# Four or two staging buffers for the value table in the dense expert sum of a PEER layer

### What is the reference?

```python
def peer(xn, w_query, sub_keys, u_tab, v_tab):
    ...
    gate = jax.nn.softmax(top_s, axis=-1).astype(xn.dtype)
    def block(args):
        xb, eb, gb = args
        u = u_tab[eb]
        act = jax.nn.gelu(jnp.einsum('thkd,td->thk', u, xb), approximate=False)
        return jnp.einsum('thk,thkd->td', gb * act, v_tab[eb])
```

### What was edited?

Before, the values of column c of a group go to a buffer of their own (four buffers, two of them `more_v`), and column c is loaded once the previous group's column c is split. After, column c goes to buffer c mod 2, `more_v` is gone, and the load of a column waits until the column two before it is split. The loads count on two semaphores instead of four.

```diff
         self.acts = acts.rearrange("(g c) p n -> g p c n", g=GROUPS)
-        self.v_t, self.vf = v_t, [vf[:, s, :] for s in range(2)]
-        self.v_in = [sems(f"v_in{s}") for s in range(CPG)]
+        self.v_t, self.vf = v_t, vf
+        self.v_in = [sems(f"v_in{s}") for s in range(2)]
...
     def load_values(self, sp, column, s):
-        sp.dma_start(self.vf[s],
+        sp.dma_start(self.vf[:, s, :],
                      self.v_t[ds(column, 1), :, :].rearrange("a p n -> (a p) n")).then_inc(self.v_in[s], 16)
...
-    more_v = sb(ctx, "more_v", [P, CPG - 2, D], F32)
-    vf = head.vf
-    vf.extend(more_v[:, s, :] for s in range(CPG - 2))
+    vf = buffers[0]
...
                 for c in range(2 if is_first(g) else 0, CPG):
-                    after(sp, v_lo, CPG * g + (c + 1 - CPG))
-                    head.load_values(sp, CPG * g + c, c)
+                    sp.wait_ge(v_lo, CPG * g + (c - 1))
+                    head.load_values(sp, CPG * g + c, c % 2)
...
                     if what == "v":
-                        act.wait_ge(v_in[c], 16 * g + 16)
-                        act.activation(vh[:, par, c, :], vf[c], ACT.Copy).then_inc(v_hi, 1)
+                        act.wait_ge(v_in[c % 2], 2 * 16 * g + (16 * (c // 2) + 16))
+                        act.activation(vh[:, par, c, :], vf[:, c % 2, :], ACT.Copy).then_inc(v_hi, 1)
...
                     pool.wait_ge(v_hi, CPG * g + (c + 1))
-                    pool.tensor_tensor(vl[:, par, c, :], vf[c], vh[:, par, c, :],
+                    pool.tensor_tensor(vl[:, par, c, :], vf[:, c % 2, :], vh[:, par, c, :],
                                        ALU.subtract).then_inc(v_lo, 1)
```

### What did one profiled run look like?

One profiled execution on the slowest core, in us unless ns is written; L12 is line 12 of the kernel. 1 busy time (PEld: TensorE's weight loads), 2 busy tenths in 40 slices (PEclk: granted clock), 3 DMA queues, 4 the chain that ended last, 5 costly groups with the idle time before them and its releaser, 6 DMA issues. The chain is left out here.

```text
span 2919.4 us, 47131 instructions
## 1 busy us (share of the span) xinstructions
PE 2794.6 (96%) x15880; PEld 1530.0 (52%) x15880; DVE 2154.2 (74%) x4204; ACT 1102.1 (38%) x1502; POOL 1685.0 (58%) x1555
## 2 busy tenths in 40 slices
PE   6998999999999999989999999699999999999998
PEld 3444763455566666656666665444444444444443
DVE  3898875211578899989999983567777778777777
ACT  4353434222344444447766663412122122122122
POOL 1333332011233444447766776688888889889884
PEclk9998998999999999999999999899999999999999
DMA  3231012011244555558888889699999999999994
GB/s 122 76 130 40 1 49 104 30 43 42 80 149 149 171 183 198 189 201 308 305 316 324 309 314 316 222 340 331 347 330 336 345 328 354 362 341 350 356 351 174
DMA packets 265183, 657.87 MB, mean 225 GB/s; under 512 B 17520, under 2 KB 116080, under 8 KB 261888
## 3 DMA queue, kind: packets, MB, share of 16 engines
q1 hardware_dynamic: 190928, 387.24, 37.1%
q0 software_dynamic: 74160, 269.52, 26.1%
HBM read 547.11 MB, written 110.10 MB: 225 GB/s over the span
## 5 line engine op out<-in xcount | busy, mean ns | idle before, releaser
L92 POOL TENSOR_TENSOR w_low<-w_ring,w_high 128x1024 f16<-128x1024 f32 x164 | 369.9, 2256 | 893.1 <-ACT w_ring L87 888.8
L1444 PE MATMUL psum<-region_y,w_high 128*128 128x384 f16 x2048 | 669.3, 327 | 7.2 <-POOL w_low L92 5.5
L1445 PE MATMUL psum<-region_y,w_high 128*128 128x384 f16 x2048 | 669.3, 327 | 0.0
L1446 PE MATMUL psum<-region_y,w_low 128*128 128x384 f16 x2048 | 669.2, 327 | 0.0
L1928 PE MATMUL psum<-scores,wh 128*128 128x512 bf16 x1536 | 584.4, 380 | 29.3 <-POOL wl L1976 26.1
L1929 PE MATMUL psum<-vl,wh 128*128 128x512 bf16 x1536 | 584.3, 380 | 0.0
L1930 PE MATMUL psum<-scores,wl 128*128 128x512 bf16 x1536 | 584.1, 380 | 0.0
L2089 DVE TENSOR_TENSOR region_x<-region_x,psum 128x1024 f32<-128x1024 f32 x192 | 234.3, 1220 | 228.9 <-PE psum L1930 225.5
L1947 ACT ACTIVATE scores<-w_ring 128x1024 bf16<-128x1024 f32 x64 | 67.1, 1048 | 666.0 <-PE psum L1930 666.0
L1497 ACT ACTIVATE ge<-psum 128x384 f32<-128x384 f32 x256 | 125.0, 489 | 414.0 <-PE psum L1446 408.8
L1444 PEld LDWEIGHTS psum<-region_y,w_high 128*128 128x128 f16 x2048 | 200.6, 98 | 134.6 <-issue 8.3
(11 more groups left out here) (262 smaller groups left out, 4953.9 us busy)
## 6 DMA issues: line engine op xcount, KB each, us to landing
w_ring<-in_u_t_dram SPq DMA_DIRECT2D x128, 512.0 KB
acts_dram<-ge SPq DMA_DIRECT2D x128, 384.0 KB
gates_dram<-scores SPq DMA_DIRECT2D x24, 2048.0 KB
scores<-gates_dram SPq DMA_DIRECT2D x30, 1536.0 KB
scores<-acts_dram SPq DMA_DIRECT2D x30, 1536.0 KB
w_ring<-in_v_t_dram SPq DMA_DIRECT2D x64, 512.0 KB
more_v<-in_v_t_dram SPq DMA_DIRECT2D x64, 512.0 KB
w_ring<-in_w_stream_dram SPq DMA_DIRECT2D x20, 512.0 KB, 3.5
```

Of the source, the lines that this page charges most:

```text
L92: pool.tensor_tensor(self.wl[:, s, :], self.wf[:, s, :], self.wh[:, s, :], ALU.subtract).then_inc(self.w_lo, 1)
L1444: pe.matmul(a, uh[:, par, row], xh[:, n, cols], start=(n == 0), stop=False)
L1445: pe.matmul(a, uh[:, par, row], xl[:, n, cols], start=False, stop=False)
L1446: last = pe.matmul(a, ul[:, par, row], xh[:, n, cols], start=False, stop=(n == KC - 1))
```

### How long did it take before?

| what | before |
|---|---|
| median of 3 runs | 2915.72 us (2915.43 to 2921.2) |
| the profiled execution's own time | 2921.2 us |
| its span in the trace | 2919.4 us |
| PE busy | 2794.6 us, 96% |
| DVE busy | 2154.2 us, 74% |
| POOL busy | 1685.0 us, 58% |
| ACT busy | 1102.1 us, 38% |
| DMA, all queues | 657.87 MB, mean 225 GB/s |

### What did the forecast say?

The prediction took TensorE and the DMA engines as full in the combine loop, with GpSimd as tight. A stall of 0.5 us in each of 30 groups, 15 us on 2915.72, gave 2930 us, range 2912 to 2985.

### Faster or slower?

Slower: a run takes 1.0% more time than it did.

| | before | after |
|---|---|---|
| median | 2915.43 us | 2949.99 us |
| the profiled execution's own time | 2921.2 us | 2946.5 us |
| its span | 2919.4 us | 2944.7 us |

The ratio is 1.0102, with a 95% interval of 1.0083 to 1.0122: slower by about 1%. One of the eight executions of the changed kernel took 10154.99 us at a mean granted clock of 0.275; it counts in the median of five above, but not in the ratio, for which the other seven (2938.84 to 2950.83 us) are taken. So the rise is 34.6 us between the medians, 29.7 us by the ratio, and 25.3 us between the two spans.

What follows compares the result with a forecast made beforehand.

Steps and rivals of the forecast that it cites:

- columns 2 and 3 keep enough lead: Combine loop, value loads: column 2 keeps 9.0 us and column 3 about 12.8 us, against gathers landing in a median 5.7 us.
- SyncE's order puts gates and activations in front of the next column 0: SyncE's issue order in the combine loop: gates follow column 3, 13 us later, so column 0 lands about 1.5 us late.
- 25.7 us: Hardware queue in the combine loop: time for gates, activations and two columns, 4.19 MB, at 163 GB/s.
- a lateness of 1.5 us: Combine loop: column 0 lands at 2567.9, about 1.5 us after ScalarE should copy it, unless the queue drains faster.
- 0.5 us in each of 30 groups: Combine loop: estimated stall per group from the late column 0, 15 us in all.
- GpSimd is as tight as TensorE: Combine loop: GpSimd's first splits of successive groups start 31.08 us apart, so a microsecond that GpSimd loses is paid.
- the way that the prediction described: Combine loop: column 0 lands late for ScalarE's copy and GpSimd loses time that is paid, 0.5 us a group.

### Why the prediction had the direction and the place, but not the size

The main cause of the rise (2915.43 to 2949.99 us, 34.6 us between the medians and 29.7 us by the ratio of 1.0102) is a loop through one DMA queue. With two buffers column 3 may be loaded only when column 1 is split, and SyncE issues in program order, so the next gates and activations (3 MB) go out behind column 3, and the next group's column 0 behind them. Column 0 is split 25.5 us after the gates' issue, and 6.8 us later column 1's split releases the next round: 32.3 us a group, against 31.3 before, which is 29 us in 30 groups; TensorE was idle for 29.4 us more between 1930 and 2900 us. Without the gates' loads (1.5 MB fewer a group), everything else of the change kept, the kernel took 2918.03 us against 2917.54 (ratio 1.0006, 0.9992 to 1.0019); with all loads, but gates and activations on ScalarE's queue and issued earlier, it took 2923.15 us (1.0012, 1.0 to 1.0025).

- **That columns 2 and 3 keep enough lead (9.0 and 12.8 us against a landing of 5.7): right.** In the changed kernel a value column lands in 5.4 us in the median, the shortest in 3.4, and GpSimd's splits of columns 1, 2 and 3 waited for ScalarE's copy in none of the groups.
- **That SyncE's order puts gates and activations in front of the next column 0, which lands too late: right, and it is the main cause.** 4.19 MB at the queue's mean rate of 163 GB/s gave 25.7 us and a lateness of 1.5 us. In the group looked at, column 0's load landed over 18 us after its issue, against a median of 5.4 over all columns. The 25.7 us was well sized too: from the gates' issue to column 0's copy, with 1.1 us of copy taken off the mean of 25.5, it was 24.4 us.
- **That this costs 0.5 us in each of 30 groups: wrong, and this is the step that missed.** This is the term of the sum that was mis-sized. The working itself gave a lateness of 1.5 us, and the stall was put at a third of that with no row behind it. The period rose by 1.0 us, 29 us in all. The forecast was +14 us and 2930 us, with a range up to 2985; the measured rise was about double or more (29.7 or 34.6 us). The way to size it was to close the loop instead of holding one landing against the old timetable: transfer, ScalarE's copy, two splits of values with one of weights between, and back to the issue.
- **That GpSimd is as tight as TensorE, and each microsecond that it loses is paid: too strong.** That its groups start 31.08 us apart does not show it tight, since every engine of the loop has the period of the slowest; it was busy for 179.24 of 200 us. GpSimd waited 79.0 us for column 0, and the kernel lost about 30 to 35. In the kernel before, ScalarE's copy is ready well ahead of the split, GpSimd comes to it late from its gathers, and it had waited 14.6 us for rows still in use, 2.9 us now: part of the late column fell where GpSimd would have waited anyway. Its last gathers and the small instructions ahead of them also took less time: in 1930 to 2880 us, the gathers into `more_rows`, `w_high` and `w_low` and the small instructions ahead of all gathers were busy for 144.5 us before and 106.1 us after, with one group fewer in that stretch. Before, they ran beside VectorE's weighing (2500.90 to 2504.46); now the weighing comes behind them, at 2522.11.
- **What the prediction did not look at: VectorE.** The activations in the same queue are needed by VectorE ahead of its adds. It waited 93.2 us for them in 30 groups. The profile puts 27.1 us of TensorE's waits down to its add, but in 16.7 us of that the bank was long free, and TensorE started with GpSimd's last split of weights. Counted by place, TensorE's pauses rose from 10.0 to 33.1 us at starts of groups, where GpSimd's split ends them, and from none to 9.2 us inside groups, where VectorE's add does. So the way that the prediction described carried about three quarters of the loss, and the one that it left out about a quarter. Both are late in the same loop, and both waits vanished together when the queue was relieved. What either would cost without the other was not settled: moving the weighing behind the first add of the changed kernel cost 59 us more (3009.34 us), and delaying the gates alone with four buffers gave 2985.23 us, most of it from products stuck under GpSimd's splits.

That neither buffers nor bandwidth is short on its own can be seen in the DMA share: it fell from 0.98 to 0.93 as the kernel got slower, and was 0.98 again with two queues at 2923.15 us.

### What carries over to other kernels?

Taking buffers from a stream does not only shorten its lead. In a queue that is issued in program order it also moves whatever stands behind the delayed load; ask which other transfers now go out later, and what is queued behind them. Then write the loop down, from one release through transfers and compute back to the same release: if its sum is above the period of the engine that sets the pace, the excess is paid in every turn. Where a profile names who ended a wait, check in the kernel which value the engine waits for, and when that value was there. A large transfer with time to spare is better given a queue other than that of a stream with little.

### What did the runs show of the hardware?

- **VectorE can be held for the whole of a run of GpSimd instructions.** With the gates delayed alone, a 128x768 product of two SBUF operands, 0.95 us elsewhere, lasted 8.3 us while GpSimd did four splits back to back. That is what the Trainium skill says, page SBUF — State Buffer, section "SBUF: two separate sides": an exclusive lock on a shared port pair, which the loser waits for in full. This trace agrees, and shows that the wait can span several GpSimd instructions. Before the change the weighing ended at 2504.46 and the splits began at 2505.29 in the group looked at, so little room was left there. In the changed kernel the weighing was late, but so was the split: the one ended at 2525.67, and the other began at 2525.74.
- **A second issuing engine gave more than issue time.** The Trainium skill, page DMA: Bandwidth & Descriptors, section "Issuing engines are not separate DMA queues", says that DMAs of several engines run on the same 16 engines and that issuing from more of them saves only the sequencer's time. Here moving 3 MB a group to ScalarE's queue (and issuing it earlier) took the kernel from 2949.99 to 2923.15 us at the same bytes, and the values no longer stood behind it; in the group looked at SyncE's issue time did not hold column 0, which went out 0.2 us after its buffer was free. The measurement decides for this case; the same page's "Queues, rings and completion order" says that a DMA engine takes turns between queues that have work, and this run agrees: column 2 of a group, issued at 2510.40, behind gates and activations that ScalarE had begun to issue at 2505.70, was there for its copy at 2518.15, 7.8 us later, where the changed kernel's column 0 took over 18.
- **A stop of TensorE of about 4 us was followed by some 5 us of matmuls at a granted clock of 0.50, the 1.2 GHz level** (with column 0 delayed alone), and one of 3.64 us in the changed kernel by two stretches of 2 us at 0.55 and 0.60 in the mean, while stops of about 1.5 us there left it at 1.00.
